# A hybrid decoder layer on eight cores: first-norm rows made a tile ahead and turned by PE, second-norm rows turned by DMA, two pool sums moved to GpSimd

## The chip, the cores and the metric

The kernel runs on the eight cores of one Trainium2 chip. Each core does one prompt sequence of 2048 tokens and 16 sample sequences of 8 tokens; the cores share nothing. The metric is device time in microseconds of the slowest core. Engines: PE multiplies matrices (and turns 128x128 blocks by multiplying with the identity), ACT does functions of one input, DVE and POOL (GpSimd) elementwise work, SP here only issues DMAs.

## The reference

One layer, with the weights shared by prompt and samples; `rms(x, g) = x * rsqrt(mean(x*x) + 1e-6) * g`:

```python
sh1, sc1, ga1, sh2, sc2, ga2 = split(silu(c) @ w_ada + b_ada, 6)
h  = rms(x, g_pre1) * (1 + sc1) + sh1                # first norm
xb, gb, pb = split(h @ w_in, 3)                      # 512 columns each
xc = causal_dwconv(xb, 4 taps)
r, i = sigmoid(xc @ w_a + b_a), sigmoid(xc @ w_i + b_i)   # block diagonal
a  = exp(-8 * r * softplus(-lam))
hr = scan(h_t = a_t * h_(t-1) + sqrt(1 - a_t**2) * i_t * xc_t)
pz = (mean of the last 2, 4, 8, 16 rows of pb, by group, minus pb) @ w_pool * pool_scale
x1 = x + ga1 * rms(concat(hr * gelu(gb), pz) @ w_out, g_post1)
h2 = rms(x1, g_pre2) * (1 + sc2) + sh2               # second norm
up = causal_dwconv(h2 @ w_up, 3 taps)                # 2 * 2816 columns
y  = x1 + ga2 * rms((gelu(up_a) * up_b) @ w_down, g_post2)
```

It also returns the last inputs of the convs, the pool and the scan.

## The kernel before, in words

Every engine has a program of its own (`pe_prog`, `act_prog`, `dve_prog`, `pool_prog`, `sp_prog`), a fixed list of steps in an order written out by hand; semaphores join them. An engine waits for the step at the head of its list and for nothing behind it, and the same holds for the DMAs that SP and POOL issue.

The core's tokens are cut into tiles `k` = 0 to 3 of 512 prompt tokens (four blocks `i` of 128 rows) and tile 4, the 128 sample tokens (`NPT` = 4, `NT` = 5). There are three stretches.

**Mixer**, tile by tile. ACT squares the x rows (`norm1`, L593) and makes rstd (L580, L582); DVE scales them to bf16 (`n1`, L908); PE turns them into columns (`T`, L468) and ACT copies the turned block out (`evT`, L623 into `hT`). PE projects: `Q` (L400, conv and gate branches, four pairs q) and `P` (L384, pool branch, four groups g). ACT evicts (`evQ` L661 to L672, `evP` L648). DVE does the conv taps (`conv`, L947 to L951), POOL casts (`xcast`, L1185), PE multiplies with the gate weights (`gates`, L413), ACT does tanh (L680), the decay (L688) and, behind POOL's square of it (`decay2`, L1193), two passes `mult` (L697, L699). DVE does the products (`btA` L959, `btB` L968), the scans (`scan`, L986), the mixing products (`mix`, L995) and the pool sums (`pool_adds`, L925 and L929, 1 to 4 adds for groups 0 to 3). PE does the pool matmuls (`Z`, L426), ACT copies them into `mixT` (`evZ`, L705). The output projection `W` (L442) of tile k-1 stands on PE behind the projections of tile k; ACT squares its rows (`sqW`, L602), DVE adds the residual (`resid`, L1008 and L1011), SP writes the result out (`spill`, L1310, to `x1scr`), ACT squares it (`norm2`, L611), DVE scales it (`n2`, L1022), PE turns it and ACT copies it into `h2T` (L627). All turns, of both norms, share two PSUM banks in one fixed order (`turns`, L74). `hb` has two slots for rows of each norm; `xn`, `xr` and `rt` have two slots of 128 rows for inputs, residuals and products.

In a tile, PE's list is: Q 0 to 3 with the gates between, P 0 to 3, W of the tile before (four blocks), first-norm turns of the next tile and second-norm turns of the last (blocks 0 and 1), Z 0 to 3, the same turns for blocks 2 and 3. In tile 0, parts 2 and 3 of `w_ada` (`ada`, L353 and L355) and their broadcasts (`bcast`, L376) stand ahead of tile 1's turns; part 5 stands in tile 1 ahead of W. DVE's list in a tile: conv 0 to 3, pool sums 0 to 3, `resid` 0, `btA`, `resid` 1, `btB` and scans, `n1` and `n2` of blocks 0 and 1 between them, `resid` 2 and 3, `mix`, `n1` and `n2` of blocks 2 and 3.

The six parts of `w_ada` (4 MB each in f32) are staged through two buffers by POOL's queue (L1134), part n when PE is done with part n-2; `w_in`, the gate and pool weights and `w_out` come on the same queue. `stage` lies over the place of `h2T`.

**Up** (`U`, L502): 22 column chunks j of `w_up`, for each five token groups (four of 510 prompt tokens, one with the samples), with the three conv taps on ACT (L748) and DVE (L1046, L1050), gelu on ACT (L752) and the product on POOL (`f`, L1219). The first four groups run, then the sample's second-norm turn, then the rest without a gap. **Down** (`Dn`, L517): 17 blocks of 128 rows, 44 matmuls each, then square, rstd, gain (L1062), residual (L1065) and the store.

## Time and profile before

| | us |
|---|---|
| median of three runs | 942.91 |
| lowest, highest | 941.45, 1045.68 |
| the profiled execution: its own time | 940.41 |
| its span, first to last instruction, slowest core | 938.9 |
| spans of its eight cores | 931.4 to 938.9 |

All rows below are of the slowest core of that execution, so a sum of rows is held against 940.41, and 1.5 us of it lie outside the span. PE is busy 756.0 us, DVE 563.8, ACT 480.9 and POOL 217.1; PE's mean granted clock is 0.887 of full speed. An engine's busy time is a sum over three stretches with different limits, so the rows that matter are those of single stretches.

### The profile page before, as it was taken

Reading aid. Unit: us, or ns where it says so; the run is one execution under the profiler, and the core shown is the slowest. Engines: PE = TensorE matmul, PEld = TensorE weight load, DVE = VectorE, ACT = ScalarE, POOL = GpSimd, SP = SyncE. Lnnn points to the kernel's source line nnn. Section 1 sums busy time; section 2 is a strip of 40 time slices with the busy share of each in tenths; the row PEclk is TensorE's granted clock in tenths of the full one; section 3 lists DMA queues with packets and bytes.
Section 4 is the critical chain, followed back from the end, with each engine's and each line's share of the span. In section 5 each row is a group of like instructions: output and inputs, shape, how many; then the busy total and the mean of one; then the engine's idle time right before and its main releaser. Section 6 shows DMA issues by size and latency. Waiting matters only on the chain.

```text
span 938.9 us, 13391 instructions; the slowest of 8 cores (931.4 to 938.9 us)
## 1 busy us (share of the span) xinstructions
PE 756.0 (81%) x3924; PEld 362.5 (39%) x3924; DVE 563.8 (60%) x868; ACT 480.9 (51%) x894; POOL 217.1 (23%) x293
## 2 busy tenths in 40 slices
PE   0467464963973973847999999999999999999996
PEld 0143112421431432523545454544545444444442
DVE  0046143668498597675788888888888872322222
ACT  1246313747777766665566666666666651111111
POOL 1001211212131132211343434434344330000000
PEclk9969555995895995869899999999999999999998
DMA  9999745024214313068941212121221125232321
GB/s 187 177 186 169 131 59 131 1 92 138 87 46 135 117 45 114 24 160 226 166 91 25 46 23 46 23 46 26 43 38 31 32 55 195 89 135 90 125 101 67
DMA packets 24632, 87.26 MB, mean 93 GB/s; under 512 B 2128, under 2 KB 2524, under 8 KB 23792
## 3 DMA queue, kind: packets, MB, share of 16 engines
q0 software_dynamic: 10544, 35.52, 23.1%
q1 hardware_dynamic: 13644, 49.66, 15.6%
q10 hardware_dynamic: 372, 1.22, 0.4%
q8 instruction: 32, 0.52, 0.2%
q14 instruction: 40, 0.33, 0.1%
HBM read 102.39 MB, written 19.53 MB: 130 GB/s over the span
## 4 chain that ended last, share of the span: by engine, by line
PE 64%; DMA 13%; DVE 11%; issue 6%; ACT 4%; another core or an unknown queue 1%; DVEq 1%; POOL 0%; ACTq 0%; POOLq 0%; SPq 0%
PE ps L502 34%; PE ps L517 17%; DMA sb_stage<-w_ada 9%; PE ps L400 5%; DVE sb_pAB L925 3%; PE ps L355 2%; PE ps L468 2%; DVE sb_rt L1008 1%; DMA sb_xr<-xs 1%; DVE sb_xc L986 1%; DMA sb_xn<-xp 1%; DMA x1scr<-sb_xr 1%; PE ps L353 1%; PE ps L442 1%
## 5 line engine op out<-in xcount | busy, mean ns | idle before, releaser
L502 PE MATMUL ps<-sb_h2T,sb_wu 128*128 128x512 bf16 (+1 forms) x1760 | 336.3, 354 | 6.1 <-ACT sb_h2T L632 6.1
L502 PEld LDWEIGHTS ps<-sb_h2T,sb_wu 128*128 128x128 bf16 x1760 | 166.7, 98 | 174.9 <-issue 6.5
L748 ACT ACTIVATE sb_acc<-ps,sb_beff,sb_vecs 128x510 f32<-128x510 f32 x176 | 134.4, 778 | 78.8 <-PE ps L502 76.3
L1046 DVE SCALAR_TENSOR_TENSOR sb_acc<-ps,sb_vecs,sb_acc 128x510 f32<-128x510 f32 (+1 forms) x220 | 143.0, 667 | 48.3 <-ACT sb_acc L748 48.1
L1219 POOL TENSOR_TENSOR sb_fT<-sb_acc 128x510 bf16<-128x510 f32 (+1 forms) x110 | 122.4, 1114 | 199.0 <-ACT sb_acc L752 143.8
L1050 DVE SCALAR_TENSOR_TENSOR sb_acc<-ps,sb_vecs,sb_acc 128x510 f32<-128x510 f32 (+1 forms) x220 | 136.4, 662 | 0.0
L517 PE MATMUL ps<-sb_wdA,sb_fT 128*128 128x512 bf16 x612 | 134.9, 379 | 0.0
L1062 DVE SCALAR_TENSOR_TENSOR sb_rt<-ps,sb_stats,sb_G 128x1024 f32<-128x1024 f32 x17 | 21.8, 1283 | 117.5 <-ACT sb_stats L582 117.5
L468 PE MATMUL ps<-sb_identb,sb_hb 128*128 128x128 bf16 x272 | 34.0, 303 | 72.0 <-DVE sb_hb L1022 36.9
L517 PEld LDWEIGHTS ps<-sb_wdA,sb_fT 128*128 128x128 bf16 x612 | 59.9, 98 | 72.2
L759 ACT ACTIVATE sb_rt<-ps 128x1024 f32<-128x1024 f32 x17 | 17.4, 1024 | 129.9 <-PE ps L517 129.9
L400 PE MATMUL ps<-sb_hT,sb_w_in_sb 128*128 128x512 bf16 (+1 forms) x320 | 69.2, 381 | 0.0
L442 PE MATMUL ps<-sb_w_out_sb,sb_mixT 128*128 128x512 bf16 x272 | 62.0, 390 | 4.0 <-DVE sb_rt L871 4.0
L752 ACT ACTIVATE sb_acc<-sb_acc 128x510 f32<-128x510 f32 (+1 forms) x110 | 61.8, 562 | 1.5 <-DVE sb_acc L1050 1.5
L468 PEld LDWEIGHTS ps<-sb_identb,sb_hb 128*128 128x128 bf16 x272 | 26.0, 136 | 82.7 <-issue 82.7
L353 PE MATMUL ps<-sb_bada,sb_sel 12*17 12x512 f32 x16 | 12.4, 869 | 50.3 <-DMA sb_stage<-w_ada 50.3
L400 PEld LDWEIGHTS ps<-sb_hT,sb_w_in_sb 128*128 128x128 bf16 x320 | 32.2, 110 | 33.6 <-issue 7.4
L869 DVE SCALAR_TENSOR_TENSOR sb_rt<-ps,sb_xr 17x1024 f32<-17x1024 f32 x2 | 2.4, 1212 | 67.3 <-PE ps L355 67.3
L442 PEld LDWEIGHTS ps<-sb_w_out_sb,sb_mixT 128*128 128x128 bf16 x272 | 27.1, 100 | 37.8 <-issue 7.8
L1185 POOL CAST sb_xcb<-sb_xc 128x512 bf16<-128x512 f32 (+1 forms) x20 | 10.9, 547 | 121.1 <-DVE sb_xc L951 121.1
L748 ACT ACTIVATE sb_acc<-ps,sb_vecs 128x136 f32<-128x136 f32 x44 | 18.1, 461 | 40.5 <-DVE ps L1032 40.5
L947 DVE SCALAR_TENSOR_TENSOR sb_xc<-sb_extc,sb_vecs,sb_xc 128x512 f32<-128x512 f32 (+1 forms) x20 | 13.4, 671 | 39.7 <-ACT sb_xc L667 39.0
(124 smaller groups left out, 815.5 us busy)
## 6 DMA issues: line engine op xcount, KB each, us to landing
sb_stage<-w_ada POOLq DMA_DIRECT2D x6, 2048.0 KB, 38.4
sb_wu<-w_up POOLq DMA_DIRECT2D x22, 512.0 KB, 5.3
x1scr<-sb_xr SPq DMA_DIRECT2D x17, 512.0 KB, 2.6
sb_x1l<-x1scr SPq DMA_DIRECT2D x17, 512.0 KB, 4.0
sb_xr<-xp SPq DMA_DIRECT2D x16, 512.0 KB, 5.2
yp<-sb_x1l SPq DMA_DIRECT2D x16, 512.0 KB, 2.9
sb_xn<-xp SPq DMA_DIRECT2D x13, 512.0 KB, 4.6
sb_wdA<-w_down POOLq DMA_DIRECT2D x1, 4608.0 KB, 33.2
```

The lines of the kernel that those rows point to most:

```text
L400: ins = pe.matmul(ps[:, 2 + 2 * (q % 2) + half, 0:N], lhsT=w_in_sb[:, 4 * half + q, kk, :], rhs=hT[:, kk, 0:N], start=(kk == 0), stop=(kk ...
L442: ins = pe.matmul(ps[:, lo + half, :], lhsT=mixT[:, kk, i * 128:(i + 1) * 128], rhs=w_out_sb[:, kk, half * 512:(half + 1) * 512], start=(k ...
L468: ins = pe.transpose(out=tb[:, c * 128:(c + 1) * 128], in_=hb[:, slot, c * 128:(c + 1) * 128], identity=identb[:])
L502: ins = pe.matmul(ps[:, 2 * (n % 4) + h, 0:N], lhsT=wu[:, j % 4, kk, h, :], rhs=h2T[:, kk, c0:c0 + N], start=(kk == 0), stop=(kk == 7))
L517: ins = pe.matmul(ps[:, r + half, :], lhsT=fT[:, j, i * 128:(i + 1) * 128], rhs=wd[:, half * 512:(half + 1) * 512], start=(j == 0), stop=( ...
L748: act.activation(out=u_acc(n, h), in_=u_ps(n, h, 0), func=AF.Identity, scale=v_ffn(h, j, 2), bias=bias).then_inc(a_acc, 1)
L752: act.activation(out=u_acc(n, 0), in_=u_acc(n, 0), func=AF.Gelu_apprx_tanh).then_inc(a_gelu, 1)
L925: c = ch.inc(v.tensor_tensor(out=n3[:, :, lo:W], in0=cur[:, :, lo:W], in1=cur[:, :, lo - sh:W - sh], op=ALU.add))
L1046: c[h] = ch.inc(v.scalar_tensor_tensor(out=a, in0=u_ps(n, h, 1), scalar=v_ffn(h, j, 1), in1=a, op0=ALU.mult, op1=ALU.add))
L1050: v.scalar_tensor_tensor(out=a, in0=u_ps(n, h, 2), scalar=v_ffn(h, j, 0), in1=a, op0=ALU.mult, op1=ALU.add).then_inc(v_c, 1)
L1062: v.scalar_tensor_tensor(out=rt2[:, i % 2, :], in0=bank2(d_bank(i)), scalar=stat(S_F, i), in1=G2[:, i // 16, :], op0=ALU.mult, op1=ALU.mul ...
L1219: g.tensor_tensor(out=fT[:, j, c0:c0 + N], in0=acc[:, n % 3, 0, 0:N], in1=acc[:, n % 3, 1, 0:N], op=ALU.mult).then_inc(g_f, 1)
```

## The change

- **First norm.** `n1` of tile k+1 is made within tile k: blocks 0 and 1 between the convs, 2 and 3 behind `btA`, each into an `hb` slot of its own. Their PE turns stand in one run between W(k-1, 1) and W(k-1, 2), and Q(k+1, 0) and Q(k+1, 1) end PE's list of tile k. In tile 0, tile 1's turns and these two Q stand ahead of w_ada parts 2 and 3; parts 4 and 5 follow in tile 1, behind tile 2's turns.
- **Second norm.** `n2` writes `hb2`; SP turns each block by one DMA transpose into `h2T` (for the samples into `mixT`, from where ACT copies it, `sample_in`). Block 3's residual and all second-norm work of tile k-2 stand in tile k.
- **Z** and `evZ` of tile k-1 stand between the P and gates of tile k; the bank of each W block is another.
- **Pool sums** 2 and 3 are done by POOL (adds, a multiply by 1/w and a subtraction), behind `decay2`.
- **rstd** is made once for two blocks where both are there (first and second norm, W blocks 2 and 3).
- **Buffers.** Residual rows 0 and 1 keep `xr`; rows 2 and 3 lie in columns of `h2T` that are not yet written, in pieces of 256 columns (`xh`). The broadcast rows lie in `G1`, `SC2`, `rt` and a place of their own. All four gain rows are loaded at the start from ACT's queue.
- **POOL's queue**: `ada(3)` ahead of `w_out`; `ada(4)` and `ada(5)` behind tile 0's pool sum 3.
- **The last output block** is finished in two halves of 512 columns, stored by SP and ACT.

The diff, cut to its core:

```diff
-def turns(k):
-
-    both = [(1, k + 1, 0), (1, k + 1, 1), (2, k - 1, 0), (2, k - 1, 1), (1, k + 1, 2), (1, k + 1, 3), (2, k - 1, 2), (2, k - 1, 3)]
...
+        xh = at("xh", 10784, [128, 2, 4, 1120])
...
+        hb2 = at("hb2", 208736, [128, 2, 1024], BF16)
...
         def w_bank(k, i):
-            return 6 if k == NPT else (0, 6, 2, 4)[i]
+            return 6 if k == NPT else (6, 2, 4, 0)[i]
...
+            Q(0, 0)
+            Q(0, 1)
+            shift_in(1)
+            for k in range(NT):
+                gates(k, 0)
+                if k == 1:
+                    bcast(2)
+                Q(k, 2)
+                gates(k, 1)
+                if k == 1:
+                    bcast(3)
+                Q(k, 3)
+                gates(k, 2)
+                if k >= 1:
+                    Z(k - 1, 0)
+                P(k, 0)
+                P(k, 1)
+                gates(k, 3)
+                if k >= 1:
+                    Z(k - 1, 1)
+                P(k, 2)
+                P(k, 3)
+                if k >= 1:
+                    Z(k - 1, 2)
+                    Z(k - 1, 3)
                 if k == 0:
+                    for i in range(4):
+                        T(1, i)
+                    Q(1, 0)
+                    Q(1, 1)
+                    ada(2)
+                    ada(3)
+                    continue
+                W(k - 1, 0)
+                W(k - 1, 1)
+                if k < NPT:
+                    for i in range(nsub(k + 1)):
+                        T(k + 1, i)
+                if k == 1:
                     ada(4)
+                    ada(5)
+                W(k - 1, 2)
+                W(k - 1, 3)
+                if k < NPT:
+                    Q(k + 1, 0)
+                    Q(k + 1, 1)
+            for g in range(4):
+                Z(NPT, g)
             shift_up()
-            for n in range(4):
+            U(0)
+            W(NPT, 0)
+            for n in range(1, 4):
                 U(n)
-            T((2, NPT, 0))
...
+                if k >= 2:
+                    sq2(k - 2, 2)
+                    sq2(k - 2, 3)
                 evQ(k, 3)
...
+                sq1(k + 1, 2)
+                sq1(k + 1, 3)
+                if k == 0:
+                    rstd1(1, 0, 4)
+                else:
+                    rstd1(k + 1, 2, 2)
+                    if k >= 2:
+                        rstd2(k - 2, 2)
+                    sqW(k - 1, 0)
+                    rstdW(k - 1, 0, 1)
+                for q in range(4):
+                    decay(k, q)
...
                 sqW(k - 1, 1)
+                rstdW(k - 1, 1, 1)
+                if k < NPT:
+                    for i in range(nsub(k + 1)):
+                        evT(k + 1, i)
                 mult(k, 0)
-                norm1(k + 1, 0)
                 mult(k, 1)
...
                 sqW(k - 1, 2)
                 sqW(k - 1, 3)
+                rstdW(k - 1, 2, 2)
+                sq2(k - 1, 0)
+                sq2(k - 1, 1)
+                rstd2(k - 1, 0)
+                sq1(k + 2, 0)
+                sq1(k + 2, 1)
+                rstd1(k + 2, 0, 2)
...
                     conv(k, q)
-                    if k == 0 and q == 1:
+                    if q == 0 and k >= 2:
+                        resid(k - 2, 3)
...
+                    if q == 1 and k >= 1:
+                        n1(k + 1, 0)
+                        n1(k + 1, 1)
...
+                    if q == 2 and k >= 2:
+                        n2(k - 2, 0)
+                        n2(k - 2, 1)
...
+                pool_adds(k, 0)
+                pool_adds(k, 1)
                 for q in range(4):
                     btA(k, q)
+                if k == 0:
+                    n1(1, 0)
+                    n1(1, 1)
+                n1(k + 1, 2)
+                n1(k + 1, 3)
+                if k >= 2:
+                    n2(k - 2, 2)
+                    n2(k - 2, 3)
+                resid(k - 1, 0)
...
+            def pool_adds(k, c):
...
+                for l in range(1, c + 2):
...
+                    n = ch.inc(g.tensor_tensor(out=n3[:, :, lo:W], in0=cur[:, :, lo:W], in1=cur[:, :, lo - sh:W - sh], op=ALU.add))
...
+                n = ch.inc(g.tensor_scalar(out=mean, in0=cur[:, :, 15:15 + TS], scalar1=1.0 / w, scalar2=None, op0=ALU.mult))
...
+                g.tensor_tensor(out=v3(pzin[:, c, 0:N], k), in0=mean, in1=e3[:, :, 15:15 + TS], op=ALU.subtract).then_inc(g_pz, 1)
...
+                if k == 0:
+                    g.wait_ge(v_n1, 8)
                 for q in range(4):
                     decay2(k, q)
+                if k < NPT:
+                    halo_c(k + 1, 0)
+                    halo_c(k + 1, 1)
+                pool_adds(k, 2)
+                hstate(k, 0)
+                hstate(k, 1)
+                pool_adds(k, 3)
                 if k == 0:
+                    ada(4)
                     ada(5)
...
+            def turn2(k, i):
+
+                sp.wait_ge(v_n2, sub(k, i) + 1)
+                need(p_ada, 6)
+                c0 = 2 + k * TM + i * 128
+                dst = mixT[:, :, 0:128] if k == NPT else h2T[:, :, c0:c0 + 128]
+                sp.dma_start_transpose(out=dst, in_=hb2_of(k, i)).then_inc(d_ts if k == NPT else d_t2[i % 2], 16)
...
+            for i in range(4):
+                load_xn(1, i)
+            load_xr(0, 0)
+            load_xr(0, 1)
...
+            for k in range(1, NT):
+                load_xn(k + 1, 2)
+                load_xn(k + 1, 3)
+                if k >= 2:
+                    spill(k - 2, 3)
+                    turn2(k - 2, 0)
+                    turn2(k - 2, 1)
+                    load_xr(k - 1, 0)
+                    load_xr(k - 1, 1)
...
+            for i in range(4):
+                turn2(NPT - 1, i)
+            spill(NPT, 0)
+            turn2(NPT, 0)
```

## Rows read from the trace of the kernel before

**Rows 1.** chain of waits in order of time: start us, us, what
```profile
43.34 47.84 DMA sb_stage<-w_ada
...
246.55 0.59 PE ps L413 x2
...
315.99 0.59 PE ps L413 x2
...
447.35 322.29 PE ps L502 x1696
```

**Rows 2.** timeline of PE: start us, us, line, operation, tiles, count
```profile
84.72 3.62 PE L384 MATMUL ps<-sb_hT,sb_w_in_sb 128*128 128x512 bf16 x16
...
125.30 3.47 PE L355 MATMUL ps<-sb_stage,sb_silu 128*17 128x512 bf16 x8
...
158.06 9.32 PE L400 MATMUL ps<-sb_hT,sb_w_in_sb 128*128 128x512 bf16 x32
167.22 0.59 PE L413 MATMUL ps<-sb_xcb,sb_wg_sb 128*128 128x512 bf16 x2
...
182.86 1.03 PE L353 MATMUL ps<-sb_bada,sb_sel 12*17 12x512 f32 x2
...
186.60 1.90 PE L355 MATMUL ps<-sb_stage,sb_silu 128*17 128x512 bf16 x8
...
258.64 3.62 PE L384 MATMUL ps<-sb_hT,sb_w_in_sb 128*128 128x512 bf16 x16
...
378.96 0.27 PE L413 MATMUL ps<-sb_xcb,sb_wg_sb 128*128 128x128 bf16 x2 [0.93 <-POOL sb_xcb L1185]
```

**Rows 3.** tile 2's stretch: us; busy PE, PEld, DVE, ACT, POOL; clock; DMA share; GB/s
```profile
246.50:316.00 69.50, 47.09 (x237) 23.10 (x238) 52.73 (x59) 52.33 (x90) 14.94 (x28) 0.78 0.30 101
```

**Rows 4.** DMA issues between 48 and 51 us, the last number us to landing
```profile
sb_stage<-w_ada POOLq DMA_DIRECT2D x1, 2048.0 KB, 68.7
sb_xn<-xp SPq DMA_DIRECT2D x2, 512.0 KB, 31.8
```

**Rows 5.** groups on DVE, 246.5 to 316: busy us, mean ns, idle before
```profile
L1008 DVE SCALAR_TENSOR_TENSOR sb_rt<-ps,sb_stats,sb_G 128x1024 f32<-128x1024 f32 x4 | 5.1, 1270 | 0.0
...
L908 DVE SCALAR_TENSOR_TENSOR sb_hb<-sb_xn,sb_stats,sb_SC 128x1024 bf16<-128x1024 f32 x4 | 4.9, 1272 | 0.0
L986 DVE TENSOR_TENSOR_SCAN sb_xc<-sb_thr,sb_stM,sb_thi 128x512 f32<-128x512 f32 x4 | 4.9, 1266 | 0.0
L1011 DVE TENSOR_TENSOR sb_xr<-sb_rt,sb_xr 128x1024 f32<-128x1024 f32 x4 | 4.9, 1224 | 0.7 <-DVE sb_rt L1008 0.7
L947 DVE SCALAR_TENSOR_TENSOR sb_xc<-sb_extc,sb_vecs,sb_xc 128x512 f32<-128x512 f32 x5 | 3.8, 751 | 10.4 <-ACT sb_xc L667 10.4
...
L968 DVE TENSOR_TENSOR sb_thi<-sb_thi,sb_mbuf 128x512 f32<-128x512 f32 x4 | 2.6, 684 | 0.0
```

**Rows 6.** timeline of POOL: its four squares in tile 0, and in tile 2
```profile
103.15 4.02 POOL L1193 TENSOR_TENSOR sb_mbuf<-sb_thr 128x512 f32<-128x512 f32 x4
...
265.49 5.79 POOL L1193 TENSOR_TENSOR sb_mbuf<-sb_thr 128x512 f32<-128x512 f32 x4 [1.89 <-ACT sb_thr L688]
```

**Rows 7.** groups on ACT, 246.5 to 316, same columns
```profile
L623 ACT COPY sb_hT<-ps 128x1024 bf16<-128x1024 bf16 x4 | 4.0, 1012 | 7.6 <-PE ps L468 7.6
...
L688 ACT ACTIVATE sb_thr<-sb_thr,sb_dvec 128x512 f32<-128x512 f32 x4 | 3.0, 803 | 0.0
...
L697 ACT ACTIVATE sb_mbuf<-sb_mbuf 128x1024 f32<-128x1024 f32 x2 | 2.1, 1042 | 0.0
...
L688 ACT ACT_TABLE_LOAD x1 | 1.3, 1283 | 0.0
```

**Rows 8.** timeline of DVE: three pool adds in tile 0, and in tile 2
```profile
93.74 2.30 DVE L925 TENSOR_TENSOR sb_pAB<-sb_pAB 128x524 f32<-128x524 f32 x3
...
266.12 4.25 DVE L925 TENSOR_TENSOR sb_pAB<-sb_pAB 128x524 f32<-128x524 f32 x3
```

**Rows 9.** spills to x1scr on SP's queue until 450 us, issue to landing
```profile
DMA to landing us min/median/max: 2.6/2.6/12.4
```

639 lines of the change are left out of this document (341 added, 298 removed).

## The prediction, made before the changed kernel was run

> **What bounds the kernel now.** I read the chain of waits first, in order of time [rows 1]. From 447.35 us on it is PE alone: 322.29 us of up-projections (L502), and the down-projections (L517) behind them. But for the last tile's halves, below, nothing in the change touches that stretch, so the question is when the sample's up-projection, the first of that unbroken run, can start. Everything before it is the mixer, and there the chain hops: weight loads (47.84 us for the third part of w_ada), then DVE, ACT and PE in turns. So I cut the mixer at the gate matmuls of each token tile, by the same chain and PE's timeline [rows 1, 2]: tile 1 at 167.22, tile 2 at 246.55, tile 3 at 315.99, the sample tile at 378.96, the unbroken run at 447.35. The stages are 167.2, 79.3, 69.4, 63.0 and 68.4 us. Then I asked what one steady stage needs: in 246.5 to 316 PE is busy 47.1, DVE 52.7 and ACT 52.3 of 69.5 us [rows 3]. No engine is full; the stage is a loop of hand-overs, and an order that fills the holes can win at most some 17 us of it.
>
> **Part 1, up to tile 1.** Before, PE finishes the last pool projection of tile 0 at 88.3, then stands in line behind parts 2 and 3 of w_ada; the second ends at 128.8 [rows 2]. Only then DVE takes up its products, scans and norm rows of tile 1, rows 2 and 3 of that tile are loaded only behind that, Q(1,0) starts at 158.1 and tile 1 passes its gates at 167.2 [rows 2]. After, tile 1's rows are loaded as soon as tile 0's are scaled, ACT squares all four right after the last pool eviction, and PE turns them and does Q(1,0) and Q(1,1) before it waits for w_ada. The rows' landing is the unknown: the two loads issued at 48.85 and 50 take 31.8 us (median) beside the weight loads [rows 4], so land near 81; the other two and two loads of residual rows now queue behind. Bounds: 81, when they come in with the first, and 118, when the weight queue empties (49.2 + 68.7 [rows 4]). I take 97, nearer to the first pair. Squares and rstd end at 100.2; four norm products of 1.27 [rows 5] at 105; POOL's decay squares, which now wait for those products, cost 1.0 each [rows 6], and with ACT's two passes of 1.04 and two copies of 1.0 [rows 7] the last turn is copied out at 111.6; Q(1,0) and Q(1,1), 32 matmuls at the 9.32 of before [rows 2], end at 121. Then both w_ada parts, 5.65 each on a PE that has been busy (182.86 to 188.5 [rows 2]), to 132.5. DVE's evictions, POOL's two held-up state copies and the first cast: gates at 138. That is 29 us earlier (34 when the rows are early, 8 when they land at 118). Part 4 of w_ada no longer has w_out ahead of it in POOL's queue: it was there by 118 before, so it is there when PE asks. Two more rows of gains are loaded from ACT's queue at the start, hidden by the 40 us until they are used.
>
> **Part 2, the steady tile.** Zero is the start of a tile's first conv tap. DVE: four convs of 2.55 (three taps of 0.75 and the gaps [rows 5]) are 10.2, and moved between them are one residual (1.27 + 1.22 + 0.1), two first-norm and two second-norm products (1.27 each): 17.7. Behind the fourth conv come cast and gates, 1.8 with their hand-overs (an estimate; the gates are 0.59), the last two pool projections, 3.62 [rows 2], and an eviction of 0.6; with the last pool matmul and mixT copy of the previous tile, now here, 24.6. ACT then does two squares (1024 columns like a pass of L697, 1.04, and 0.2 for the accumulator), a table load of 1.28 and rstd, a second rstd, two squares of the W rows with theirs, four decays (0.80), four turn copies (1.01) and the first product pass (1.04 twice) [rows 7]: 18.0, so 42.6. DVE stands from 36.6 to there; it has used the time for its norm products. Then DVE alone: twice a pair of products (0.68 each) and a pair of scans (1.27 each), two residuals, four mixing products of the width of the first pair [rows 5]: 15.0. Loop: 57.6 us. PE's work (W, 64 matmuls, and Q for the next tile) fits beside it. What leaves: four PE turns and four copies of the kind of L623, 1.01 each [rows 7], per tile, now DMAs; two of four pool sums leave DVE.
>
> What that costs: POOL now does eleven more operations of 512 columns per tile, six of them while DVE runs its last 15 us. Three such adds took DVE 2.30 us with POOL idle and 4.25 with POOL's squares beside them [rows 8], and POOL's four squares 5.79 in place of 4.02 [rows 6]. So each contended pair costs DVE 0.65 to 0.75: 4 us for six; between 0 (POOL falls into DVE's idle 6 us) and 8 (all eleven). I take 3.5: **61 us a tile**, against 69.4 and 63.0.
>
> The Trainium skill, "SBUF — State Buffer", section "Who interferes with whom", says that a DVE instruction with two SBUF inputs contends with a GpSimd instruction that reads SBUF, and that the loser blocks fully. The trace agrees in kind, 4.25 against 2.30 us [rows 8]; by the full block (1.0 for each of six) the tile would be 63.6 in place of 61.
>
> Tile 1 has besides the two broadcasts, two ACT copies and the last two w_ada parts with DVE's evictions in its middle, about 9 us: 70, before 79.3. Their data, issued near 125, is there at 173 even if it takes the 47.8 us of before [rows 1], and PE asks at about 177; the residual rows 2 and 3 of tile 0, whose place is in the staged weights, load behind that, 5 us in those 9.
>
> **Part 3, the DMA turns.** Sixteen prompt tiles and one sample tile are now turned by SP's queue: per tile of rows 256 KB in and out. No row shows a DMA turn. Nearest are the spills of the same queue, 512 KB, landing in 2.6 us at least and 12.4 at most [rows 9]; a gain is excluded, as its saved copy on ACT, 1.01, is counted above. I take 4, near the spill's median of 2.6 with something for the pieces. What is queued behind: the residual rows' loads and spills (now in pieces of 256 columns, wanted 15 us later), and on DVE the second-norm product that needs the slot of two turns ago. In a steady tile turns are issued at 15 and the slot is needed at 32: hidden up to about 8 us each.
>
> At the end the turns are on the path. In the sample tile, by the same count with 128-column rows, the last residual of tile 3 ends 44.7 us after the first conv, its norm rows 5.1 later; then come, back to back on SP, four turns and later the sample's. Meanwhile PE has pool sums of the sample, the shift, U(0), W of the sample, U(1), U(2) until 63.5 (some 3.5 for each group of 16, as in [rows 2]), so with turns of 4 us U(3) hardly waits, and the sample's U comes at 73.5 from the conv, 70.3 from the gates: 2 us more than before's 68.4, since residual 3 and all second norms of tile 3 now stand in this stage.
>
> **The last tile's halves.** Square, two small steps and a DVE pair (as L1008 and L1011, 1.27 and 1.22 [rows 5]) after the last matmul become two half-width pairs; the DMA of a half goes while the second half is computed. Worth 0 to 1 us, I take 0.5.
>
> **The sum.** 138 + 70 + 61 + 61 + 70.3 = 400.3 for the start of the unbroken run, against 447.35: 47 earlier; with 0.5 at the end, 47.5 of the profiled execution's 940.4 (span 938.9 and 1.5 around it): **893 us**. The median of the runs is 942.9, 2.5 above the profiled one.
>
> **Rivals.**
> - *The loop stays.* ACT and DVE wait for each other at new places and tiles 2 and 3 take 69.4 and 63.0 as before: +10.4, 903 us. For it: DVE's 52.7 busy us [rows 3] and contention are near my 61. Against: the trace has a hole of 7.6 us on ACT at the first norm's turns [rows 7], which the new order closes.
> - *Rows late.* Tile 1's rows land when the weight queue empties, 118: +21, 914 us. For it: 31.8 us for the first pair. Against: that pair was there 37 us before the queue emptied [rows 4].
> - *Turns middling.* With X us for each turn, one after another, the sample's U is at 51.4 + 5X from the conv in place of 73.5, and each of three tiles waits 2X + 19 - 42.6 if that is positive. X = 8: +18, 911 us; X = 12.4, the highest spill: +40 and 3.6, 937 us.
> - *Turns slow, the other side.* The same mechanism decides from X = 12.9 on, where both terms eat all 47.5 us; with X = 16, beyond any row, 58 + 25 = +83: 976 us, slower. Against: the spills' median is 2.6 us and even their highest is below 12.9 [rows 9].
>
> On the third of these, the Trainium skill ("VectorE: DVE Perf Modes", section "The three transpose paths") gives 1309 ns for 128x128 by DMA, an estimate of 10.5 us for the eight blocks of a turn if they go one after another: 923 us by the formula; "Advanced Engine Details and Errata", section "X-Bar Transpose (TRN2)", calls such DMAs as fast as regular ones. No trace here shows either.
>
> **How the numbers follow.** Chances: forecast 0.55, loop stays 0.15, rows late 0.12, turns middling 0.12, turns slow 0.06. 2% is about what a measurement of this kernel can tell from no change, and 2% of 940.4 is 18.8, so below 921.6 is faster: the first three and most of the fourth's lower half, 0.87; same 0.07; slower 0.06. Low end: rows at once (-5) and no contention on three tiles (-10.5), 877, and a few us for what I counted as waits, 872. High end: the loop rival and the turns at X = 8 together, 921, rounded to 922.
>
> **What would show it.** Right: gates of tile 1 (L413's successor) near 138, and 61 us between later ones; ACT without its idle 7.6 us at the first norm's turns; DVE idle some 6 us before its first scan product; POOL's adds stretched by a third and DVE's beside them; turns landing in 3 to 6 us; the unbroken run from about 400. Wrong: ACT waiting for x rows past 100; PE waiting for SP's turns at the fourth and fifth group of the up-projection for over 10 us; a steady tile over 66; a stretch of second-norm products waiting for a slot.

## The result and the profile after

The changed kernel takes 917.4 us (median of four runs, 916.42 to 920.47) beside 942.18 us for the kernel before on the same chip: a ratio of 0.9748, 95% interval 0.9714 to 0.9782, so 2.5% faster. The forecast was 893, 47.5 us faster; some 24 us came, about half. The 942.18 is over all four runs, but every time below leaves disturbed runs out, as the ratios do, and so a few differ by up to 2 us from what the expectations quote.

The profiled execution took 918.27 us, with a span of 916.7 on its slowest core, core 3, from which rows of the changed kernel are taken unless another is named. In its chain of waits (start, us, what) two places answer to [rows 1, 2]: the gates of tile 1, which were at 167.22, and the start of the unbroken run, which was at 447.35.

```profile
144.85 1.01 PE ps L462 x2
...
428.69 319.35 PE ps L532 x1696
```

The run starts 18.7 us earlier, not 47, and is itself no longer than before (320.6 us in the mean of eight cores, 321.8 before). To see which stage fell short I read the first gate matmul of each tile, and the first 187-column group of the up-projection, from PE's timeline of all eight cores and took the mean; a stage is the time from a tile's gates to the next, as in the prediction, whose figures were those of one core and differ by up to 4 us.

| us, mean of eight cores | Q(0,0) | gates of tile 1 | tile 1 | tile 2 | tile 3 | sample stage | run starts |
|---|---|---|---|---|---|---|---|
| before | 60.2 | 164.4 | 78.4 | 69.4 | 63.0 | 68.2 | 443.4 |
| forecast | | 138 | 70 | 61 | 61 | 70.3 | 400.3 |
| changed kernel | 70.5 | 144.7 | 80.2 | 62.8 | 60.8 | 75.4 | 423.9 |

So the steady tiles came as forecast, and three stages did not: the start (+6.7), tile 1 (+10.2) and the sample stage (+5.1); the 23.6 us by which the run starts late are these and 1.6 more. Even the first projection of all comes 10 us later than before.

In tile 2 (us; busy PE, PEld, DVE, ACT, POOL; granted clock; DMA share; GB/s) the stretch of [rows 3] went from 69.5 to 63.6 us on these cores. DVE's and ACT's busy time fell by 2.4 and 6.2 us, POOL's rose from 14.9 to 35.0. ACT's turn copies now wait for nothing, against 7.6 us in [rows 7].

```profile
225.41:289.02 63.61, 51.77 (x205) 21.12 (x206) 50.34 (x50) 46.15 (x79) 34.98 (x39) 0.76 0.53 134
```

The operation that no row of before could price, the DMA turn: SP is busy 1.26 us (median) with the issue of each, and it lands 3.3 us later.

```profile
L1502 SPq DMA_TRANSPOSE sb_h2raw<-sb_hb x16: 1217/1256/1586, 236.2 to 417.1; - x16
...
DMA to landing us min/median/max: 3.1/3.3/4.3
```

### The profile page after: what moved, and what is told of

It reads as the page before. It is cut to its first block, busy times and chain, and to the rows that moved or that the text cites. A ratio compares the mean times of both kernels' runs of the same rounds, so it can differ in the third digit from the quotient of the medians.

```text
span 916.7 us, 13066 instructions; the slowest of 8 cores (908.2 to 916.7 us)
## 1 busy us (share of the span) xinstructions
PE 753.1 (82%) x3788; PEld 351.5 (38%) x3788; DVE 552.0 (60%) x821; ACT 458.5 (50%) x855; POOL 292.7 (32%) x350
## 4 chain that ended last, share of the span: by engine, by line
PE 69%; DVE 8%; issue 7%; ACT 6%; DMA 6%; another core or an unknown queue 1%; POOL 1%; SPq 0%; DVEq 0%; ACTq 0%; POOLq 0%
PE ps L532 35%; PE ps L555 17%; PE ps L448 4%; DMA sb_stage<-w_ada 4%; PE ps L495 3%; PE ps L433 3%; PE ps L394 2%; DMA x1scr<-sb_xh 2%; DVE sb_rt L1112 1%; PE ps L392 1%; PE ps L546 1%; DVE sb_xc L1090 1%; ACT sb_junk L641 1%; ACT sb_junk L651 1%
## 5 line engine op out<-in xcount | busy, mean ns | idle before, releaser
L532 PE MATMUL ps<-sb_h2raw,sb_wu 128*128 128x512 bf16 (+1 forms) x1760 | 337.6, 354 | 6.2 <-DVE sb_acc L1161 3.2
L532 PEld LDWEIGHTS ps<-sb_h2raw,sb_wu 128*128 128x128 bf16 x1760 | 166.6, 97 | 176.7 <-issue 12.6
L555 PE MATMUL ps<-sb_wdA,sb_fT 128*128 128x512 bf16 x576 | 126.9, 379 | 0.0
L448 PE MATMUL ps<-sb_hT,sb_w_in_sb 128*128 128x512 bf16 (+1 forms) x320 | 77.4, 411 | 22.7 <-DVE sb_rt L1112 17.3
L495 PE MATMUL ps<-sb_w_out_sb,sb_mixT 128*128 128x512 bf16 x272 | 74.3, 442 | 11.1 <-ACT sb_mixT L753 9.6
L555 PEld LDWEIGHTS ps<-sb_wdA,sb_fT 128*128 128x128 bf16 x576 | 56.4, 98 | 68.0
L1349 POOL CAST sb_xcb<-sb_xc 128x512 bf16<-128x512 f32 (+1 forms) x20 | 15.2, 762 | 83.0 <-DVE sb_xc L1055 83.0
L651 ACT ACTIVATE sb_junk<-ps 128x1024 bf16<-128x1024 f32 x17 | 17.3, 1018 | 47.1 <-PE ps L495 47.1
L1357 POOL TENSOR_TENSOR sb_mbuf<-sb_thr 128x512 f32<-128x512 f32 (+1 forms) x20 | 23.0, 1172 | 45.9 <-ACT sb_thr L736 35.0
L433 PE MATMUL ps<-sb_hT,sb_w_in_sb 128*128 128x512 bf16 (+1 forms) x160 | 35.8, 389 | 0.0
L462 PE MATMUL ps<-sb_xcb,sb_wg_sb 128*128 128x512 bf16 (+1 forms) x40 | 12.4, 399 | 28.2 <-POOL sb_xcb L1349 26.2
```

What stands on the lines that cost most here:

```text
L433: ins = pe.matmul(ps[:, 2 + g, 0:N], lhsT=w_in_sb[:, 8 + g, kk, :], rhs=hT[:, kk, 0:N], start=(kk == 0), stop=(kk == 7))
L448: ins = pe.matmul(ps[:, 2 + 2 * (q % 2) + half, 0:N], lhsT=w_in_sb[:, 4 * half + q, kk, :], rhs=hT[:, kk, 0:N], start=(kk == 0), stop=(kk ...
L495: ins = pe.matmul(ps[:, lo + half, :], lhsT=mixT[:, kk, i * 128:(i + 1) * 128], rhs=w_out_sb[:, kk, half * 512:(half + 1) * 512], start=(k ...
L532: ins = pe.matmul(ps[:, 2 * (n % 4) + h, 0:N], lhsT=wu[:, j % 4, kk, h, :], rhs=h2T[:, kk, c0:c0 + N], start=(kk == 0), stop=(kk == 7))
L555: ins = pe.matmul(ps[:, r + half, :], lhsT=fT[:, j, i * 128:(i + 1) * 128], rhs=wd[:, half * 512:(half + 1) * 512], start=(j == 0), stop=( ...
L651: ch.inc(act.activation(out=junk[:], in_=bank2(w_bank(k, i)), func=AF.Square, accum_out=stat(S_W, s)))
```

## The experiments

All edits are to the changed kernel, but for the table's last row. Where POOL's, DVE's or a wait's count changes with a step's place, the diffs leave it out. Columns from Q(0,0) on are means of eight cores as above. The runs were taken in several sets, in which the kernel before took 939.9 to 943.4 us; so the times of two rows compare to within some 4 us only, and their ratios better.

| kernel | us | ratio to before, 95% | Q(0,0) | gates of tile 1 | tile 1 | tile 2 | tile 3 | sample | run starts |
|---|---|---|---|---|---|---|---|---|---|
| changed | 917.4 | 0.9714-0.9782 | 70.5 | 144.7 | 80.2 | 62.8 | 60.8 | 75.4 | 423.9 |
| two gain rows late | 910.0 | 0.9657-0.9700 | 61.1 | 138.6 | 80.1 | 62.7 | 59.9 | 74.9 | 416.2 |
| x rows first | 911.5 | 0.9687-0.9748 | 54.5 | 139.4 | 80.9 | 62.5 | 60.1 | 74.8 | 417.8 |
| gain rows split 16 + 1 | 901.7 | 0.9549-0.9612 | 56.9 | 130.8 | 80.3 | 62.5 | 60.3 | 75.4 | 409.5 |
| w_ada first on PE | 932.8 | 0.9899-0.9951 | 69.2 | 157.8 | 81.4 | 62.9 | 60.7 | 74.8 | 437.6 |
| fifth part's eviction early | 910.5 | 0.9652-0.9699 | 69.4 | 143.6 | 74.2 | 62.4 | 60.6 | 74.3 | 415.1 |
| all sums on DVE | 907.1 | 0.9635-0.9680 | 69.2 | 145.4 | 79.9 | 58.2 | 53.9 | 73.0 | 410.4 |
| one sum on POOL | 910.1 | 0.9633-0.9665 | 71.6 | 144.7 | 81.9 | 59.7 | 55.2 | 74.4 | 415.9 |
| w_up behind the spill | 916.5 | 0.9725-0.9797 | 70.4 | 144.5 | 80.2 | 62.2 | 59.7 | 73.9 | 420.4 |
| warm PE | 911.9 | 0.9667-0.9705 | 70.3 | 144.8 | 80.2 | 62.0 | 59.1 | 71.1 | 417.1 |
| four edits | 901.5 | 0.9561-0.9615 | 60.3 | 137.7 | 75.1 | 63.2 | 60.0 | 71.6 | 407.5 |
| and all sums on DVE | 895.8 | 0.9454-0.9520 | 61.4 | 139.2 | 75.4 | 58.4 | 54.0 | 71.0 | 398.0 |
| and POOL's issue later | 884.4 | 0.9355-0.9386 | 61.5 | 135.2 | 72.4 | 58.6 | 54.2 | 70.4 | 390.7 |
| the same, rows split | 877.6 | 0.9280-0.9335 | 57.3 | 129.7 | 70.8 | 58.2 | 54.3 | 70.1 | 383.1 |
| before, rows split | 938.6 | 0.9938-0.9973 | 54.9 | 162.6 | 78.6 | 69.5 | 63.0 | 68.6 | 442.3 |

**The start.** The one thing added ahead of the first projection is two more gain rows on ACT's queue.

```diff
-            for r, pi in enumerate((0, 2, 3, 5)):
+            for r, pi in enumerate((0, 2)):
                 act.dma_start(out=row_of(pi), in_=gvec_d[r:r + 1, :].to_broadcast([17, D])).then_inc(d_gb[r], 16)
...
             save_mod(0)
+            for r, pi in ((2, 3), (3, 5)):
+                sp.dma_start(out=row_of(pi), in_=gvec_d[r:r + 1, :].to_broadcast([17, D])).then_inc(d_gb[r], 16)
```

> The changed kernel, but the two gain rows that it added to ACT's queue at the start (SC2's and g2row's) are loaded by SP's queue behind the first saved row, as the kernel before did. Theory (the two small loads hold up the x rows behind them and the first weights): the x rows on ACT's queue land near 25 to 27 us again and not at 38 to 40, Q(0,0) starts near 60 and not near 70, the gates of tile 1 come at 135 and not at 145, and as nothing behind gives this back the time is 7 to 10 us below the changed kernel's 917.4, so near 909. Rival (the rows are late because the memory itself was slower at the start of that run, or because tile 1's rows on SP's queue share it): no mark moves by over 2 us, 917.

Near the theory: x rows in 23.8 and 26.4 us, Q(0,0) at 61.1, 910.0 us; only the gates came at 138.6 and not at 135. Then none ahead of the x rows, the other three by SP as above:

```diff
-            for r, pi in enumerate((0, 2, 3, 5)):
-                act.dma_start(out=row_of(pi), in_=gvec_d[r:r + 1, :].to_broadcast([17, D])).then_inc(d_gb[r], 16)
             act.dma_start(out=xn[:, 1, :], in_=src_x(0, 1)).then_inc(d_xn[1], 16)
             act.dma_start(out=x0b[:, 1, :], in_=src_x(0, 3)).then_inc(d_x0[1], 16)
+            act.dma_start(out=row_of(0), in_=gvec_d[0:1, :].to_broadcast([17, D])).then_inc(d_gb[0], 16)
```

> The changed kernel with all gain rows behind the x rows: ACT's queue loads its two x rows first and then SC1's gain row, SP's queue the other three behind the first saved row. It asks whether each small load costs (four of them: x rows land 38 to 40 us after their issue, two: 24 to 27). Theory (a price for each load, some 6 us on the x rows and 4 on the weights): x rows land near 12 us, the first part of w_ada near 28 to 30, Q(0,0) at 54 to 56, gates of tile 1 another 2 to 5 us below the 138.8 of the kernel with two rows late; 905 to 908. Rival A (only loads into several tiles at once or only the third and fourth cost): as with two rows late, 910. Rival B (SC1's gain row is now late, behind 1 MB of x rows: DVE's first eviction waits for it): the first part of w_ada is read early but its eviction waits, Q(0,0) no earlier than 60.

The x rows landed in 10.3 and 13.8 us and Q(0,0) came at 54.5, 6.6 us earlier again, yet the gates of tile 1 did not follow (139.4), and the time, 911.5 us, missed the 905 to 908 expected. Three gain rows now stood on SP's queue ahead of tile 1's rows, two of which took 46.5 us (median): the cost seems to have moved to another queue, which no run here tests by itself. The price per load was shown, its cause not: 68 KB is little, and bytes moved in the first 45 us hardly differ. So the same loads stayed in place and only their shape changed:

```diff
-                act.dma_start(out=row_of(pi), in_=gvec_d[r:r + 1, :].to_broadcast([17, D])).then_inc(d_gb[r], 16)
+                act.dma_start(out=row_of(pi)[0:16, :], in_=gvec_d[r:r + 1, :].to_broadcast([16, D])).then_inc(d_gb[r], 16)
+                act.dma_start(out=row_of(pi)[16:17, :], in_=gvec_d[r:r + 1, :]).then_inc(d_gb[r], 16)
```

> The changed kernel with the four gain rows at the same place of ACT's queue, but each 17-row broadcast issued as two loads, 16 rows and the seventeenth. Same bytes, eight loads in place of four. With four, the x rows landed 38 to 40 us after their issue, with two 24 to 27, with none ahead 10 to 14, though the bytes moved by 45 us hardly differ (8.15, 8.24 and 8.06 MB). Theory (a load whose slowest dimension is 17 is not spread: its 68 KB go through one of the 16 DMA engines, and the share of the x rows and weights on that engine stands behind them, which is what the semaphores wait for): split, the x rows land at 10 to 20 us, the first part of w_ada is read by 30 and Q(0,0) starts at 54 to 60, gates of tile 1 at 138 to 140, time 908 to 911. Rival (each small load costs by itself, or a broadcast does): eight loads are worse than four, x rows past 40, Q(0,0) at 70 to 75, 917 to 925.

Eight loads in place of four, and 15.7 us less: 901.7, better than expected, with the gates at 130.8. The issues of the first 12 us (tile and source, queue, count, KB each, median us to landing), first in the changed kernel, then with its rows split:

```profile
sb_stage<-w_ada POOLq DMA_DIRECT2D x2, 2048.0 KB, 44.9
...
sb_xn<-xp SPq DMA_DIRECT2D x1, 512.0 KB, 8.0
...
sb_xn<-xp ACTq DMA_DIRECT2D x1, 512.0 KB, 37.9
sb_x0b<-xp ACTq DMA_DIRECT2D x1, 512.0 KB, 40.2
```

```profile
sb_stage<-w_ada POOLq DMA_DIRECT2D x2, 2048.0 KB, 32.9
...
sb_xn<-xp SPq DMA_DIRECT2D x1, 512.0 KB, 6.0
...
sb_xn<-xp ACTq DMA_DIRECT2D x1, 512.0 KB, 11.8
sb_x0b<-xp ACTq DMA_DIRECT2D x1, 512.0 KB, 14.7
```

The SP queue's x row lands as soon as before; the ones behind the gain rows land in 11.8 and 14.7 us in place of 37.9 and 40.2, and the first two parts of w_ada 12 us earlier (median). From four loads to two, and from two to none, the x rows came 13 to 14 us earlier, so each costs 6 to 7. An estimate from the trace: the core moves 181 GB/s in the first 45 us by 16 DMA engines, 11.3 GB/s each; if 68 KB go through one of them alone, as the theory has it, they take 6.2 us.

The Trainium skill ("DMA: Bandwidth & Descriptors", section "Why a DMA increments its semaphore by 16 and not by 1") states that a copy is split over the largest number of engines, 16 at most, that divides the slowest dimension of both sides, which for 17 rows is one. The runs agree: with 16 + 1 rows the x rows land within 1.5 us of the run with no gain row ahead (10.3 and 13.8). That the shape of the load is the cause is shown; that it is one engine is not, as no view here shows the engines singly.

**PE's place in line** at the end of tile 0 was the prediction's main reason for the start.

```diff
                 if k == 0:
+                    ada(2)
+                    ada(3)
                     for i in range(4):
                         T(1, i)
                     Q(1, 0)
                     Q(1, 1)
-                    ada(2)
-                    ada(3)
                     continue
```

(DVE's two evictions go behind tile 0's pool sums.)

> The changed kernel with PE's order at tile 0's end put back: the third and fourth parts of w_ada, and DVE's evictions of them, ahead of tile 1's turns and first two projections; the rows themselves stay as early as they are. Theory (the prediction's: what this part brings is that PE no longer stands behind the weights): PE waits from 98 to about 120 for the third part, the turns come at 133 to 138, the gates of tile 1 near 155 to 158 in place of 144.9, time 927 to 930. Rival (the early rows and DVE's order did it, PE's place in line hardly matters): gates at 145 to 149, 917 to 921.

Gates at 157.8, as expected, and 932.8 us, more than the 927 to 930: the order of PE, and with it the place of DVE's evictions, is worth 13.1 us at the gates. The two were moved together and are not told apart. PE's timeline of this run:

```profile
99.64 1.23 PE L392 MATMUL ps<-sb_bada,sb_sel 12*17 12x512 f32 x2 [2.22 <-DMA sb_stage<-w_ada]
...
111.31 1.86 PE L392 MATMUL ps<-sb_bada,sb_sel 12*17 12x512 f32 x2 [4.40 <-DMA sb_stage<-w_ada]
...
124.96 1.01 PE L427 MATMUL ps<-sb_identb,sb_hb 128*128 128x128 bf16 x8 [5.13 <-DVE sb_hb L1011]
...
158.39 1.01 PE L464 MATMUL ps<-sb_xcb,sb_wg_sb 128*128 128x512 bf16 x2 [14.93 <-POOL sb_xcb L1351]
```

The weights were there at 99.6 and 111.3, earlier than the 118 I had taken, but PE's turns wait until DVE has evicted both parts and made the norm rows, and the gates 14.9 us more for POOL's cast.

**Tile 1.** The fifth part of w_ada (part 4 by its number in the prediction) ends on PE at 189.1, the sixth waits 6.66 us. What it waits for stands on DVE behind a pair of products, which itself waited 7.30 us for ACT, and a pair of scans:

```profile
187.23 1.84 PE L385 MATMUL ps<-sb_silu,sb_stage 128*128 128x17 bf16 x64
195.72 1.86 PE L392 MATMUL ps<-sb_bada,sb_sel 12*17 12x512 f32 x2 [6.66 <-DVE sb_sh2T L978]
...
205.59 7.07 PE L495 MATMUL ps<-sb_w_out_sb,sb_mixT 128*128 128x512 bf16 x32 [1.53 <-DVE sb_g2row L972]
```

```profile
190.70 1.29 DVE L1072 TENSOR_TENSOR sb_thi<-sb_thi,sb_mbuf 128x512 f32<-128x512 f32 x2 [7.30 <-ACT sb_mbuf L747]
191.91 3.47 DVE L1090 TENSOR_TENSOR_SCAN sb_xc<-sb_thr,sb_stM,sb_thi 128x512 f32<-128x512 f32 x2
195.31 0.27 DVE L978 TENSOR_TENSOR sb_sh2T<-ps,sb_vecs 128x136 bf16<-128x136 f32 x1
```

```diff
                 resid(k - 1, 0)
+                if k == 1:
+                    ev_ada(4)
                 btB(k, 0)
...
                 if k == 1:
-                    ev_ada(4)
                     ev_ada(5)
```

> The changed kernel, but DVE takes up the fifth part of w_ada ahead of the first product-with-b of tile 1 in place of behind the two first scans. Theory (in tile 1 PE waits 6.7 us with the sixth part for that eviction, goes cold in the wait, and ACT and DVE then wait 16.7 and 8.7 us for what follows): PE's wait goes, the sixth part runs at 5.7 and not 8.3 us, tile 1's stage (gates to gates) falls from 80.6 to 71 to 75, time near 910. Rival (the stage is bounded by DVE and ACT taking turns, the w_ada parts only fill a hole): the wait goes and the stage stays within 2 us of 80.6, time 916 to 918.

```profile
189.59 1.86 PE L392 MATMUL ps<-sb_bada,sb_sel 12*17 12x512 f32 x2 [0.55 <-DVE sb_sh2T L978]
...
199.10 7.07 PE L495 MATMUL ps<-sb_w_out_sb,sb_mixT 128*128 128x512 bf16 x32 [1.53 <-DVE sb_g2row L972]
```

The wait is 0.55 us, W starts 6.5 us earlier and tile 1's stage is 74.2. The theory held but for one detail: the sixth part still takes 8.0 us; PE had waited 3.0 us ahead of the fifth too.

**Pool sums.** The prediction counted it as relief for DVE that two of four sums leave it, against 3.5 us of contention.

```diff
-            return (v_pz, 2 * k + g + 1) if g < 2 else (g_pz, 2 * k + g - 1)
+            return (v_pz, 4 * k + g + 1)
...
-                pool_adds(k, 0)
-                pool_adds(k, 1)
+                for g in range(4):
+                    pool_adds(k, g)
```

(On POOL both calls go.)

> The changed kernel with all four pool sums on DVE again, as before; the order of the rest stays. Theory (the prediction's: POOL's eleven operations a tile slow DVE by 3.5 us, but DVE's four longer sums, some nine operations of 0.65 to 0.75, would come back, about 6 us, half of them into DVE's wait for the square roots): the steady tile goes from 62.3 (mean of 63.6 and 61.1) to 63 to 65, time 918 to 924. Rival (contention costs as much as the sums are worth, or more): the steady tile goes to 59 to 61, the scans at 1.27 and not up to 2.2 us, time 912 to 916.

Here my expectation missed: 907.1 us, steady tiles 58.2 and 53.9, beyond even the rival. DVE's two pairs of products and two pairs of scans in tile 2 (start, us, idle before), in the changed kernel and with the sums on DVE:

```profile
266.00 2.12 DVE L1072 TENSOR_TENSOR sb_thi<-sb_thi,sb_mbuf 128x512 f32<-128x512 f32 x2 [3.97 <-ACT sb_mbuf L747]
268.04 3.42 DVE L1090 TENSOR_TENSOR_SCAN sb_xc<-sb_thr,sb_stM,sb_thi 128x512 f32<-128x512 f32 x2
...
273.95 3.00 DVE L1072 TENSOR_TENSOR sb_thi<-sb_thi,sb_mbuf 128x512 f32<-128x512 f32 x2
276.88 3.79 DVE L1090 TENSOR_TENSOR_SCAN sb_xc<-sb_thr,sb_stM,sb_thi 128x512 f32<-128x512 f32 x2
```

```profile
265.20 1.29 DVE L1069 TENSOR_TENSOR sb_thi<-sb_thi,sb_mbuf 128x512 f32<-128x512 f32 x2 [1.45 <-ACT sb_mbuf L747]
266.41 2.46 DVE L1087 TENSOR_TENSOR_SCAN sb_xc<-sb_thr,sb_stM,sb_thi 128x512 f32<-128x512 f32 x2
...
271.35 1.29 DVE L1069 TENSOR_TENSOR sb_thi<-sb_thi,sb_mbuf 128x512 f32<-128x512 f32 x2
272.56 2.45 DVE L1087 TENSOR_TENSOR_SCAN sb_xc<-sb_thr,sb_stM,sb_thi 128x512 f32<-128x512 f32 x2
```

With nine operations more ahead of them, the products start 39.9 us behind the gates in place of 40.6: DVE had been waiting for ACT's square roots (3.97 us, now 1.45) and, ahead of that, 5.44 us for rstd. The sums cost nothing there. The four pairs take 7.49 in place of 12.33 us; POOL's sums ran beside every one of them. POOL's own three adds, 1.04 us each when alone, took 5.01 there.

Then one of the two:

```diff
+            return (g_pz, k + 1) if g == 2 else (v_pz, 3 * k + min(g, 2) + 1)
...
                 pool_adds(k, 1)
+                pool_adds(k, 3)
```

> The changed kernel with only the longest of the two moved pool sums (the fourth: six operations on POOL) back on DVE; the third (five operations) stays on POOL. Theory (contention: each POOL operation beside DVE's products and scans slows them by so much): about half the gain of putting both back, so steady tiles near 60 and 57.5 (both back: 58.2 and 53.9; none: 62.8 and 60.8), time 911 to 913. Rival (a hand-over: whatever of the sums stays on POOL holds up the chain, or one of the two alone does it): steady tiles within 1 us of one of the two ends.

```profile
266.78 2.10 DVE L1072 TENSOR_TENSOR sb_thi<-sb_thi,sb_mbuf 128x512 f32<-128x512 f32 x2 [3.99 <-ACT sb_mbuf L747]
268.81 3.42 DVE L1090 TENSOR_TENSOR_SCAN sb_xc<-sb_thr,sb_stM,sb_thi 128x512 f32<-128x512 f32 x2
...
274.71 1.29 DVE L1072 TENSOR_TENSOR sb_thi<-sb_thi,sb_mbuf 128x512 f32<-128x512 f32 x2
275.92 2.46 DVE L1090 TENSOR_TENSOR_SCAN sb_xc<-sb_thr,sb_stM,sb_thi 128x512 f32<-128x512 f32 x2
```

59.7 and 55.2 (60 and 57.5 by the theory), so more than half of the gain in these stages (by the ratios to before the two runs cannot be told apart): the third sum, still on POOL, lies beside the first pairs, which are as slow as with both (2.10 and 3.42); the fourth had lain beside the second pairs, which are as fast as without any (1.29 and 2.46). DVE waits for ACT as long as in the changed kernel (3.99 us), so what came back is contention alone, and its price depends on where it falls. A product goes from 0.65 to 1.05 or 1.50 us, a POOL add from 1.04 to 1.67.

**The sample stage.** W of tile 3 in the kernel before, and then PE's timeline in the changed kernel: W, the group that waits for SP's turns, the start of the unbroken run.

```profile
388.11 13.98 PE L442 MATMUL ps<-sb_w_out_sb,sb_mixT 128*128 128x512 bf16 x64
```

```profile
369.56 19.23 PE L495 MATMUL ps<-sb_w_out_sb,sb_mixT 128*128 128x512 bf16 x64 [3.83 <-ACT sb_mixT L753]
...
420.49 4.98 PE L532 MATMUL ps<-sb_h2raw,sb_wu 128*128 128x512 bf16 x16 [3.01 <-DMA sb_h2raw<-sb_hb]
428.69 1.48 PE L532 MATMUL ps<-sb_h2raw,sb_wu 128*128 128x187 bf16 x16 [3.23 <-DVE sb_acc L1161]
```

Core 3 is not typical here: W takes 19.2 us on it and on core 2, 15.4 to 16.2 on the other six, 16.7 in the mean (13.9 before).

```diff
             load_u(0)
+            g.wait_ge(d_x1[2], 16 * NPT)
+            g.wait_ge(d_x1[3], 16 * NPT)
             load_u(1)
```

> The changed kernel, but the second to fourth blocks of w_up are loaded only when tile 3's last two residual rows have been spilled. Theory (1.5 MB of w_up issued 5 us ahead of the last spill hold it up to 15.5 us, and SP turns tile 3's rows only behind it): the spill lands in 4 us, the turns are issued 10 us earlier, the up-projection's fourth group waits no longer, and the unbroken run starts 4 to 6 us earlier; 912. Rival A (the sample's rows bound the start of the unbroken run, by DVE, ACT and SP's last turn): the fourth group no longer waits, the fifth waits that much longer, run start and time within 1.5 us. Rival B: the later w_up blocks are themselves missed, the second block's groups wait.

Rival A: the spills land in 4.0 and 6.2 us and U(3) waits 0.35, but the next group then waits 4.75 us for ACT's copy of the sample's rows, and the stage is 1.5 us shorter, 1.0 of it in W, which this edit does not touch; the time is the same within its interval.

```profile
411.83 3.61 PE L532 MATMUL ps<-sb_h2raw,sb_wu 128*128 128x512 bf16 x16 [0.35 <-DMA sb_h2raw<-sb_hb]
420.19 5.06 PE L532 MATMUL ps<-sb_h2raw,sb_wu 128*128 128x187 bf16 x35 [4.75 <-ACT sb_h2raw L677]
```

A turn beside those loads lands in 8.0 us (median of four), not 3.3.

```diff
+            def warm(n):
+                for kk in range(n):
+                    pe.matmul(ps[:, 6, :], lhsT=w_out_sb[:, 0, 0:128], rhs=w_out_sb[:, kk % 8, 0:512], start=True, stop=True)
...
-                pe.wait_ge(g_xcb, 4 * k + q + 1)
...
+                if k == NPT:
+                    warm((0, 6, 3, 3)[q])
+                pe.wait_ge(g_xcb, 4 * k + q + 1)
...
+                if k == NPT - 1 and i == 0:
+                    need(a_th, 4 * (k + 1) + 4)
+                    warm(8)
                 need(a_Z, 4 * k + 4)
```

> The changed kernel with 20 matmuls of 512 columns whose results nobody reads (products of w_out with itself, into a bank that the next gates or W overwrite), put where PE waits in the sample tile: six, three and three ahead of its second to fourth gates, eight ahead of W of tile 3. Theory (W of tile 3 takes 19.2 us where it took 14.0 before because PE, with only 128-column matmuls and waits ahead of it, comes to it at half clock): W takes 14 to 15 us, the last residual rows come 4 to 5 us earlier, and the time is 3 to 5 us lower, 913. Rival (the added matmuls hold up gates, or the clock stays down whatever PE does): W stays at 19 us, or the gates come that much later; 917 to 922.

W takes 13.97 us after eight useless matmuls (14.2 in the mean of eight cores), the stage 71.1. (Tile 3, which this edit does not touch, is 59.1 here: stages scatter by 1 to 2 us between runs.)

```profile
358.56 1.89 PE L454 MATMUL ps<-sb_w_out_sb 128*128 128x512 bf16 x8
362.34 13.97 PE L504 MATMUL ps<-sb_w_out_sb,sb_mixT 128*128 128x512 bf16 x64 [1.89 <-ACT sb_mixT L762]
```

The stretch ahead of W and W's first half, as windows (columns as above; the clock is the third number from the end): the changed kernel, this one, and the kernel before.

```profile
350.14:369.56 19.42, 9.82 (x76) 7.86 (x77) 12.29 (x32) 10.58 (x30) 6.08 (x15) 0.55 0.40 110
369.56:380.40 10.84, 10.84 (x33) 4.09 (x34) 4.56 (x4) 4.42 (x11) 1.76 (x4) 0.64 0.26 48
```

```profile
344.24:362.34 18.10, 13.52 (x96) 8.50 (x97) 12.28 (x32) 10.51 (x30) 6.07 (x15) 0.75 0.42 118
362.34:369.30 6.96, 6.96 (x33) 3.16 (x34) 3.77 (x3) 4.47 (x11) 0.90 (x3) 1.00 0.40 75
```

```profile
379.00:388.11 9.11, 7.02 (x72) 6.40 (x73) 4.88 (x16) 5.07 (x18) 2.52 (x10) 0.63 0.01 3
388.11:395.10 6.99, 6.99 (x36) 3.22 (x34) 5.06 (x15) 3.92 (x9) 2.98 (x6) 1.00 0.00 1
```

On core 3 of the changed kernel PE is busy 9.8 of 19.4 us ahead of W and W's first half has a granted clock of 0.64, a mix of the two levels, 1.2 and 2.4 GHz; with the fill it is busy 13.5 of 18.1 and W has 1.00. Before, it was busy 7.0 of 9.1 and came to W without a wait.

**Together.** First two gain rows late, the fifth part's eviction early, w_up behind the spill and the warm PE, by the diffs above; then all sums on DVE as well.

> Four edits together: two gain rows late, the fifth part's eviction early, the later w_up blocks behind the spill, twenty warming matmuls in the sample tile. Alone they gave (against 917.4) 7.4, 7.0, 0.9 and 5.1 us. Theory (three places one behind the other on the chain, so they add): gates of tile 1 at 138.8, its stage 74, steady tiles 62.3, sample stage 71, unbroken run at 408 to 410, time 897 to 899. Rival (what the start gains is lost in tile 1, since the last parts of w_ada land when they land): 900 to 904.

> The four edits together (901.5) and all pool sums on DVE. Theory (they stand at different places of the chain and add): gates of tile 1 at 138 to 139, tile 1 at 75, steady tiles 58 and 54, sample stage 69 to 71, unbroken run at 395 to 398, time 888 to 891. Rival (with the sums on DVE, PE's or ACT's order takes over in tile 1 or the sample tile): 893 to 897.

901.5 and 895.8, both in the rival's range, though not for its reason: each stage is within some 1 us of what its edit gave alone. The second was taken where the kernel before is 3.6 us slower (943.4 and 939.9); by the ratios the sums gave 9.5 us, near the theory's 10.5 to 13.5. With the sums on DVE the slowest core's run starts at 404.8, where the mean is 398.0. Tile 1 is still 5 us above the forecast, and ahead of its gates POOL stands in line. Its timeline with five edits: it waits 4.62 us to issue the sixth part, then does tile 0's state copies and at 138.83 the cast that the gates wait for.

```profile
135.21 0.88 POOL L1275 DMA_DIRECT2D sb_stage<-w_ada  x1 [4.62 <-PE ps L394]
136.08 2.53 POOL L1371 COPY sb_stM<-sb_xc 128x1 f32<-128x1 f32 x2
...
138.83 0.60 POOL L1356 CAST sb_xcb<-sb_xc 128x512 bf16<-128x512 f32 x1
```

```diff
-                if k == 0:
-                    ada(4)
-                    ada(5)
                 hstate(k, 2)
...
                 tail_c(k, 1)
+                if k == 1:
+                    ada(4)
+                    ada(5)
```

> The same, and POOL issues the fifth and sixth part of w_ada only behind the second cast of tile 1 and not ahead of tile 1's state copies and first cast. Theory (POOL stands up to 4.6 us in line behind the sixth part's issue, which waits for PE, and the gates of tile 1 wait for its cast): gates 2 to 3.5 us earlier, the parts still there when PE asks at 180 to 188, time 2 to 3 us below the kernel without it. Rival (the two parts land later than PE asks: tile 1 gives it back, PE waits for them): same time or up to 10 us more.

And the later issue, on POOL and then on PE:

```profile
126.70 0.61 POOL L1356 CAST sb_xcb<-sb_xc 128x512 bf16<-128x512 f32 x1 [1.72 <-DVE sb_xc L1061]
...
136.18 0.87 POOL L1275 DMA_DIRECT2D sb_stage<-w_ada  x1 [4.42 <-PE ps L394]
```

```profile
137.18 0.59 PE L468 MATMUL ps<-sb_xcb,sb_wg_sb 128*128 128x512 bf16 x2 [1.54 <-DVE sb_SC L979]
```

The cast runs at 126.70, 12 us earlier, and the gates wait for DVE's eviction alone. 884.4 us, 11.3 less and not 2 to 3: 4.0 us at the gates and 3.0 in tile 1, where the parts, landing in 27.5 us, are there when PE asks; the slowest core's run starts at 394.8, 10.0 earlier, the mean of eight 7.3. The 3.0 us all lie between the first and the second gates, which are 10.3 us apart without this edit and 7.3 with it (mean of eight). These are the windows between the two, without and with it, columns as above:

```profile
139.69:150.49 10.80, 10.80 (x22) 3.50 (x23) 0.75 (x1) 3.64 (x5) 0.81 (x4) 0.53 1.06 205
```

```profile
137.18:144.72 7.54, 7.54 (x23) 2.68 (x24) 2.24 (x2) 3.64 (x5) 2.41 (x2) 0.77 1.02 153
```

PE is busy throughout in both; after a wait of 5.03 us for the cast its granted clock is 0.53, after one of 1.54 us 0.77.

Last, the rows split in the kernel before, and in the best one in place of moving two of them:

```diff
-            act.dma_start(out=xr[0:17, 0, :], in_=gvec_d[0:1, :].to_broadcast([17, D])).then_inc(d_gb[0], 16)
+            act.dma_start(out=xr[0:16, 0, :], in_=gvec_d[0:1, :].to_broadcast([16, D])).then_inc(d_gb[0], 16)
+            act.dma_start(out=xr[16:17, 0, :], in_=gvec_d[0:1, :]).then_inc(d_gb[0], 16)
...
```

> The kernel before the change with its own two gain rows at the start of ACT's queue each issued as two loads, 16 rows and the seventeenth. Theory (each unspread load holds the first x rows and weights up by some 6 us and 4 us): x rows on ACT's queue land at 12 to 15 us after their issue and not at 23 to 26, Q(0,0) at 54 to 57 and not at 60. What comes of that is open, since that kernel's tile 1 then waits for the third and fourth part of w_ada: 936 to 942. Rival (two such loads cost nothing, only four do): Q(0,0) at 60, 942.

> The five edits that gave 885.1, but the gain rows are split into 16 and 1 at their old place in ACT's queue and not moved to SP's. Theory (alone the split gave 14.2 us, moving two rows gave 7.4; the difference of 6.8 lies ahead of tile 1 and carries through): gates of tile 1 at 128 to 130, unbroken run at 384, 878 to 880. Rival (POOL's later issue and the earlier start overlap, the fourth part of w_ada bounds both): gates at 133 to 135, 883 to 885.

In the kernel before the split brings Q(0,0) from 60.2 to 54.9, but the gates only from 164.4 to 162.6 and the time 0.4% down; that its tile 1 then stands behind w_ada fits [rows 2] and was not tested. In the best kernel it gives 6.8 us, as its theory said: 877.6, 6.9% below the kernel before.

## Why the prediction was right and wrong

**The steps that held.** The bound: 19.5 of the 21.2 us by which the cores' spans got shorter (mean of eight) lie ahead of the unbroken run. Tile 1's rows early: ACT squares them from 99.5 without a wait (97 forecast), w_ada parts 2 and 3 follow at 5.6 us each; with two gain rows late ACT has the last of the rows at 97.3, and the gates come at 138.6 (138 forecast). Steady tiles: 62.8 and 60.8 for 61 and 61, though for a mixed reason, below. The turns: 3.3 us for 4, hidden in the steady tiles; the 10.5 us of the other estimate did not come. The halves: the end lies 7.2 us behind the last matmul, 7.8 before (0.5 forecast).

**The steps that failed** were three terms of the sum, each a cost taken as hidden or priced too low.
- *"Two more rows of gains are loaded from ACT's queue at the start, hidden by the 40 us until they are used."* I asked who uses these rows and not who stands behind them: the x rows on the same queue and the weights on the same DMA engines. Taken as 0, they cost 6.1 us at the gates of tile 1 (two rows late) and some 7 in all; all four cost 13.8 at the gates and some 16 in all.
- *"...with DVE's evictions in its middle, about 9 us: 70"*. I summed the work put into tile 1 and did not walk DVE's list: the eviction that frees the bank stands behind products that wait for ACT. 6.0 us of the 10.2 are this (74.2 when moved), and 3.0 more went when POOL issued the last parts later. I had counted POOL's copies and cast as time ahead of the gates, but not what PE does behind that wait (6.2 us in the changed kernel): it runs the first gates, a broadcast and Q at a lower clock, so that the second gates come 9.9 us behind the first, and 7.3 when the wait is short.
- *"some 3.5 for each group of 16, as in [rows 2]"*. The price was of a PE at work. In the sample stage it has short matmuls and waits ahead of W, and W's four groups take 16.7 us (19.2 on the slowest core), not 14: 2.7 of the 5.1 us. The fill returned 4.3, of which 2.5 in W and 1.3 ahead of it; what makes up the rest of the 5.1 is not separated.

**Right for a mixed reason.** 61 us for a steady tile was a loop of 57.6 and 3.5 of contention. The loop without POOL's sums is 58.2 and 53.9, the contention 4.6 and 6.9, inside the 0 to 8 given. But I listed the sums' leaving as relief though my own count had DVE stand idle from 36.6 to 42.6: the sums fit there, so this part of the change cost 9 to 10 us. By the Trainium skill's rule of a full block ("SBUF — State Buffer", section "Who interferes with whom") the estimate was 63.6; the tiles measured 62.8 and 60.8. Whether an operation was blocked whole or slowed the rows leave open: a POOL add beside DVE's products took 1.67 us, close to its own 1.04 and a product's 0.65 together.

**The rivals.** None of them happened: the loop did not stay, tile 1's rows were on time, turns took a quarter of 12.9 us. The second was near in kind, as it had the loads at the start as a danger, but not the ones that were added. The late start, tile 1's queue and PE's lower clock were in no rival, which is why the likeliest time was 24 us off. The range held it by luck: its upper end was added up from two rivals that did not happen.

## What to carry to other kernels

Price a moved or added DMA by what stands behind it, on its queue and on the DMA engines it uses, not by when its data is wanted; give it a partition count that is a multiple of 16, and the odd row a load of its own. For each step that frees a buffer, walk the list of the engine that does it and add the waits ahead of it. Work taken off an engine in a stretch where it waits is worth nothing, and beside its later work it may cost: count idle time at the place where the work stood.

## What the runs showed of the hardware

A broadcast of 4 KB into 17 rows, 68 KB in all, held up what stood behind it by 6 to 7 us; as 16 and 1 rows, four of them delayed it by 1.5 us at most. Twenty matmuls without use shortened W from 16.7 to 14.2 us (mean of eight cores) and the kernel by some 5. A DMA turn of 128 rows of 1024 bf16 lands in 3.3 us, and in 8.0 beside 1.5 MB of weight loads.
